# DeltaNet inverse: the transposed X for the level of blocks of 2 written by VectorE instead of turned and copied

### Which function is being tuned?

```
    a_low = jnp.where(strict, jnp.einsum('nbhid,nbhjd->nbhij', kb, kc) * decay, 0.0)
    m_unit = a_low + jnp.eye(CHUNK, dtype=kc.dtype)
    rhs = jnp.concatenate([vc * bc[..., None], kb * jnp.exp(G)[..., None]], axis=-1)
    sol = lax.linalg.triangular_solve(m_unit, rhs, left_side=True, lower=True, unit_diagonal=True)
```

### What was edited?

For the level of blocks of 2 (n = 1), X before it is the identity minus one strip, so its transpose can be written down from the strip of level 1: where a token's index modulo 4 is 1 or 2, the row of the strip is taken with the factor -1 and the identity is added; the other rows are those of the identity. The factor is a new column of `chan` (`k.turned_rows`). VectorE writes `XT` for both head groups, each right behind its cut of level 1, with a drain between. TensorE no longer turns X at this level, ScalarE no longer copies it, the fill "XT2" goes out of the list of bank A[2p+1], and the product XY2 waits for the new semaphore `XT_made`. In all five steps that takes away ten times four turns and ten copies, and adds ten VectorE instructions of 128x512 elements, each with a drain ahead of it. SBUF addresses of all other tensors stay as they were.

```diff
+A_FILLS[1].remove("XT2")
...
+        XT_made = [k.sem(f"dn_XT_made{p}") for p in range(2)]
...
-                            (A if n == 1 else B)[2 * p].wait_emptied(pe, step, f"XY{s // 2}")
-                            turn(A[2 * p + 1], step, f"XT{s}", lambda h: O[p][c][:, h, :])
+                            if n > 1:
+                                B[2 * p].wait_emptied(pe, step, f"XY{s // 2}")
+                                turn(A[2 * p + 1], step, f"XT{s}", lambda h: O[p][c][:, h, :])
                         for p in range(2):
                             A[2 * p].wait_emptied(pe, step, f"Y{s}")
-                            A[2 * p + 1].wait_emptied(pe, step, f"XT{s}")
+                            if n == 1:
+                                pe.wait_ge(XT_made[p], step + 1)
+                            else:
+                                A[2 * p + 1].wait_emptied(pe, step, f"XT{s}")
...
-                            A[2 * p + 1].wait_filled(act, step, f"XT{s}")
-                            act.activation(XT[2 * p][:], h4(A[2 * p + 1].t[:]), ACT.Copy
-                                           ).then_inc(A[2 * p + 1].emptied, 1)
+                            if n > 1:
+                                A[2 * p + 1].wait_filled(act, step, f"XT{s}")
+                                act.activation(XT[2 * p][:], h4(A[2 * p + 1].t[:]), ACT.Copy
+                                               ).then_inc(A[2 * p + 1].emptied, 1)
...
                         if d == 1:
                             dve.drain()
                             cut(dve, q // 2, 0).then_inc(first_strip[q // 2], 1)
+                            dve.drain()
+                            dve.scalar_tensor_tensor(out=XT[q - 1][:], in0=strip[q // 2][0][:], scalar=k.turned_rows,
+                                                     in1=all_heads(k.ident), op0=ALU.mult, op1=ALU.add
+                                                     ).then_inc(XT_made[q // 2], 1)
...
+    chan[:, V_ROW] = np.where((np.arange(P) % 4 == 1) | (np.arange(P) % 4 == 2), -1.0, 0.0)
```

More of the change, by code:

```diff
@@ L69 @@
 V_MLG = V_DNG + 1
-N_CHAN = V_MLG + 8
+V_ROW = V_MLG + 8
+N_CHAN = V_ROW + 1
 R_DT, R_FB, R_IB, R_AL, R_M0 = 0, 16, 24, 32, 48
@@ L2654, in build @@
         k.ones = k.const[:, C_ONES:C_ONES + P]
+        k.turned_rows = k.chan[:, V_ROW:V_ROW + 1]
         k.level = lambda n: k.const[:, C_LEV + n * P:C_LEV + (n + 1) * P]
```

### What did one profiled run look like?

How to read it: one execution, slowest core, us unless ns; L and a number is a source line. 1 busy time by engine, 2 the same in 40 slices (tenths; PEclk the granted TensorE clock), 3 DMA queues, 4 the chain that set the end, 5 groups by cost and what they waited for, 6 DMA issues and landing times. The chain is left out here.

```text
span 3468.0 us, 48349 instructions
## 1 busy us (share of the span) xinstructions
PE 3281.3 (95%) x19680; PEld 2709.8 (78%) x19680; DVE 2291.9 (66%) x2436; ACT 1768.7 (51%) x2260; POOL 298.5 (9%) x302
## 2 busy tenths in 40 slices
PE   5899998999999999999979999959999999999995
PEld 0799998989999998999869998846666666666663
DVE  1587547656665666445574352678888888888886
ACT  2455323323433233666573233537777777777774
POOL 0000000001100001311212000010000100100000
PEclk8999999999999999999989999979999999999997
DMA  9422323545455553312436333869999999999998
GB/s 414 164 91 84 148 111 123 178 165 187 169 185 185 177 184 107 77 38 74 122 86 211 121 132 134 308 228 349 390 399 396 376 395 398 386 384 395 396 372 324
DMA packets 176358, 794.42 MB, mean 229 GB/s; under 512 B 17460, under 2 KB 70068, under 8 KB 96948
## 3 DMA queue, kind: packets, MB, share of 16 engines
q1 hardware_dynamic: 158180, 699.81, 54.0%
q0 software_dynamic: 17136, 86.91, 7.6%
q10 hardware_dynamic: 864, 5.27, 0.4%
HBM read 729.48 MB, written 62.46 MB: 228 GB/s over the span
## 5 line engine op out<-in xcount | busy, mean ns | idle before, releaser
L2557 DVE TENSOR_TENSOR expert_lo<-expert_ring,first_expert_hi 128x2048 fp32r<-128x2048 f32 x288 | 660.0, 2292 | 111.7 <-ACT first_expert_hi L2494 108.0
L2494 ACT ACTIVATE first_expert_hi<-expert_ring 128x2048 fp32r<-128x2048 f32 x285 | 546.9, 1919 | 175.0 <-PE bank L2441 175.0
L2440 PE MATMUL bank<-expert_lo,xeT_hi 128*80 128x512 f32 x1024 | 402.1, 393 | 0.0
L472 PE MATMUL bank<-h_hi,part_hi 128*128 128x320 f32 x960 | 301.6, 314 | 8.2 <-DVE part_lo_x L860 4.5
L2439 PE MATMUL bank<-first_expert_hi,xeT_hi 128*80 128x512 f32 x768 | 303.2, 395 | 1.2 <-DVE xeT_lo L2562 1.2
L2441 PE MATMUL bank<-first_expert_hi,xeT_lo 128*80 128x512 f32 x768 | 299.2, 390 | 0.0
L472 PE MATMUL bank<-h_lo,part_hi 128*128 128x320 f32 x960 | 298.2, 311 | 0.0
L860 DVE TENSOR_TENSOR part_lo_x<-part_x,part_hi 128x1024 fp32r<-128x1024 f32 x120 | 149.3, 1245 | 152.7 <-ACT part_hi L684 145.5
L2557 DVE TENSOR_TENSOR expert_lo<-expert_ring,expert_hi 128x2048 fp32r<-128x2048 f32 x96 | 219.6, 2287 | 43.5 <-ACT expert_hi L2494 43.5
L684 ACT ACTIVATE part_hi<-part_x 128x1024 fp32r<-128x1024 f32 x120 | 127.3, 1061 | 217.3 <-PE bank L472 197.6
L472 PE MATMUL bank<-s_hi,part_hi 128*128 128x320 f32 x720 | 226.7, 315 | 4.0 <-DVE part_lo_x L860 4.0
(11 more groups left out here) (406 smaller groups left out, 7630.5 us busy)
## 6 DMA issues: line engine op xcount, KB each, us to landing
expert_ring<-d_wgate SPq DMA_DIRECT2D x128, 1024.0 KB, 7.3
expert_ring<-d_wup_e SPq DMA_DIRECT2D x128, 1024.0 KB, 7.8
expert_ring<-d_wdown SPq DMA_DIRECT2D x128, 1024.0 KB, 10.3
mod_slot<-d_wmod SPq DMA_DIRECT2D x56, 1024.0 KB, 6.7
part_b<-d_win SPq DMA_DIRECT2D x90, 512.0 KB, 3.2
front_ring<-d_wmod SPq DMA_DIRECT2D x40, 1024.0 KB, 8.3
front_ring<-d_win SPq DMA_DIRECT2D x29, 1024.0 KB, 4.8
d_proj<-out_rows POOLq DMA_DIRECT2D x86, 320.0 KB, 2.4
```

Of the source, the lines that this page charges most:

```text
L472: mm = pe.matmul(part_bank[j][:, 0:HALF_T], w, a[:, kk, :], start=(kk == 0 and x == 0), stop=(kk == HALF_K - 1 and x == 2))
L2440: pe.matmul(out[0:CAP, :], a_hi, lo, start=False, stop=False)
L2494: act.activation(w_hi[n % NSPLIT][:], w[:, n % NSLOT].rearrange("p (k n) -> p k n", n=HALF), ACT.Copy).then_inc(s["we_high"], 1)
L2557: dve.tensor_tensor(w_lo[n % NSPLIT][:], w[:, n % NSLOT].rearrange("p (k n) -> p k n", n=HALF), w_hi[n % NSPLIT][:].bitcast(F32), ALU.subt ...
```

### How long did it take before?

| what | value |
|---|---|
| median of 3 runs | 3465.98 us |
| lowest and highest | 3464.9 and 3468.81 us |
| the profiled execution's own time | 3469.74 us |
| span of its trace | 3468.0 us |
| TensorE busy, share of the span | 95% |
| VectorE busy | 66% |
| ScalarE busy | 51% |
| GpSimd busy | 9% |
| mean granted TensorE clock | 0.976 of full |

### What was predicted before the run?

Bound by TensorE's rows and when VectorE lets it into level 2. Per step +2.66 blocking less 0.96 for level 2, +8.5 us in five, plus 7.0 for the clock: 3465.98 becomes 3481.5 us, range 3472.5 to 3490.

### Did it help?

About level: a run takes 0.35% more time than it did.

The changed kernel takes 3478.75 us (median of 7 runs, 3477.79 to 3480.3) against 3466.59 of the kernel before: ratio 1.0035, 95% interval 1.0023 to 1.0046, so 12.2 us slower. The forecast was 3481.5 us (15.5 more than the 3465.98 it started from), range 3472.5 to 3490.0. The profiled execution's span is 3478.5 us (3468.0 before).

What follows compares the result with a forecast made beforehand.

Steps and rivals of the forecast that it cites:

- Level 2: TensorE's level 2, paced by ScalarE: without turns and copies 4.01 us instead of 4.97, gain 0.96 us per step.
- The new instruction by itself: VectorE's 128x512 instruction with two SBUF tensors: 0.75 us alone, bounds 0.61 and 0.89.
- The blocking: VectorE's new instructions wait for GpSimd's strips at SBUF; first X_even +2.66 us per step; blocked cases 0.55 and 0.22.
- Net per step: DeltaNet step: +2.66 from VectorE's delay less 0.96 from level 2, +1.70 us, +8.5 us in five steps.
- The clock: TensorE idle ahead of level 2 lowers its clock: 1.76 us per fall, four steps of five, 7.0 us; chance 0.55.
- Passing on: Later phases are queued behind the DeltaNet on each engine, so its +8.5 us passes to the end.
- The clock held in all steps: Rival on TensorE: same blocking chain, no fall of the clock, +8.5 us, 3474.5 us; chance 0.22.
- VectorE keeps SBUF: Rival: new instruction goes ahead of GpSimd's waiting strip; 0.19 us shorter per step, -1.0 us, 3465.0; chance 0.15.
- GpSimd keeps SBUF: Rival, group 1's eleven strips: each further strip passing VectorE costs 1.25 us per step; 3488 to about 3540; chance 0.05.

Runs made afterwards that it cites:

- e1: The changed kernel, but GpSimd's first strip of each head group waits until VectorE has written XT; 3467.05 us, ratio 1.0000 to the kernel before.
- e3: The changed kernel with group 0's new instruction behind the cut of group 1, group 1's behind two scoresT; 3468.26 us, ratio 1.0003 to before.
- e7: The changed kernel, new instructions moved behind group 1's cut and behind two scoresT, GpSimd waiting for each; 3465.07 us, ratio 0.9992 to before.
- e5: The changed kernel plus 6 and 14 identity turns on TensorE into a free bank, ahead of level 2; 3475.0 us, ratio 1.0024 to before.
- e6: The kernel before plus the ten new instructions at the change's places, turns and copies kept; 3483.64 us, ratio 1.0048.

### Why was the prediction right, point by point?

**Level 2.** Forecast 4.01 us without turns and copies, measured 3.96 where the clock held; gain 1.01 instead of 0.96 us per step.

**The new instruction by itself.** 0.75 us from the wider rows of its kind; e1 measured 752 ns.

**The blocking.** This decided the sign, and e1 and e3 show it: GpSimd's strips and the new instructions, each with two tensors in SBUF, don't run side by side, and whoever stands in line goes next. The Trainium skill (SBUF — State Buffer, Who interferes with whom) says that a VectorE instruction with two SBUF inputs contends with a GpSimd instruction that reads SBUF, that the ports the two share are an exclusive lock, and that the order of issue decides who is blocked; e3 agrees, with 1.78 and 1.54 us instead of 0.75. An instruction with one of its two tensors in a PSUM bank isn't held up: in e7 two `scoresT` take as long while GpSimd is idle as beside its row of strips:

```profile
1587.33 1.28 DVE L1344 TENSOR_TENSOR scoresT<-bank,decayT 128x512 f32<-128x512 f32 x2
...
1591.73 1.28 DVE L1344 TENSOR_TENSOR scoresT<-bank,decayT 128x512 f32<-128x512 f32 x2
```

The size of the blocking was slightly too large. An instruction that waits was to end after the other by its own length less 0.12, taken from a row with a later twin; it ends 0.54 after GpSimd, its own 0.75 less 0.21. Twice in a step, that makes 2.49 us instead of 2.66. Net per step +1.51 and +1.62 where the clock held, against +1.70 forecast, which was 0.1 to 0.2 us too much per step.

**The clock.** The mechanism was right (e5), both factors of its term too large. It fell in three steps, not four, and a fall cost 1.29 to 1.32 us (level 2 at 5.25 and 5.28 instead of 3.96), not 1.76: 3.9 us instead of 7.0. The price was taken from 32 turns that TensorE makes back to back. In level 2 it also waits for ScalarE: in the third step its 16 rows of products take 1537.38 - 1535.28 = 2.10 us, its 16 rows of Y 1.86, so about 0.24 us of waiting lies in the 3.96, which a slower TensorE takes up. That is an estimate and covers half of the 0.44 between the two prices; the rest isn't broken down. This is the term of the sum that was mis-sized most: 3.1 us, of the 3.3 between the forecast (+15.5) and the measured difference (+12.2). The blocking's 0.8 too much (8.5 against 11.66 - 3.9 = 7.7) is in good part made up by the 0.5 by which the medians differ more than the traces. The range was wide enough for the time to lie in it without any fall, so that it does shows nothing of the clock; the stretches and e5 do.

**Passing on.** The DeltaNet's 11.66 us in the trace reappear as 12.2 in the medians, so nothing that can be seen was taken up behind it.

**Rivals.** The clock held in all steps: not so, 0.83 in three of the five stretches; with the idle time filled it gave 3475.0, against 3474.5 forecast for it. VectorE keeps SBUF, GpSimd keeps SBUF: refuted by e3's two instructions.

**Left open.** Why the clock fell in the second, fourth and fifth step and not in the first and third, with the same waits to 0.2 us ahead of level 2, no run shows; in e6, with the same waits again, it fell in the second, third and fourth. In e3, with one wait of 1.04 to 1.45 us ahead of level 2, it stayed at 1.00 in all five.

### What carries over to other kernels?

Before an instruction is moved to an engine with idle time, look at what the engine beside it does in the same microseconds: an instruction with two tensors in SBUF on VectorE beside a two-tensor instruction of GpSimd costs about its own length and the rest of the other's (here up to 1.78 us instead of 0.75), and the trace shows that as an instruction that is longer than its twins. Then look for a place where it collides with nothing; here two places further down VectorE's list and two waits per step on GpSimd turned 12 us lost into 4 gained, and the use of the free bank made it 6. When rows are removed, see which buffers they leave free: a wait for a bank may go with them.

### What was not expected of the hardware?

- With no drain and no gap between two VectorE instructions, a GpSimd instruction that waits still goes in between (e3: 1.78 us beside 0.74 to 0.75 alone).
- In a row of GpSimd strips VectorE gets its turn after one of them, in all five steps of e3 (1.53 to 1.55 us).
- Idle stretches of about 1.0 and 1.8 us, with four turns between, brought the granted clock down in three of five steps; 20 turns that compute nothing kept it up and saved 3.75 us.
